# Low-rank projections read straight from PSUM, reordered gate banks, a direct state cast, and four more turned chunks on VectorE in a two-layer hybrid decoder

### Which function is being tuned?

```python
def hybrid_layer(x, ...):                       # twice, then a final rmsnorm
    h = rmsnorm(x, norm_g)
    proj = h @ w_in                             # 1024 -> A | z,x,B,C,dt | q_a 256, kv_a 128, k_rope 32, c_z 384
    y_a = a_b * conv3(a_c * a_h) * silu(a_z)
    y_b = ssd_branch(...)
    y_c = mla_branch(...)
    return x + concat([y_a, y_b, y_c]) @ w_out

def ssd_branch(...):                            # 6 heads of 64, 2 groups, state 128, 16 chunks of 128 tokens
    x, B, C = silu(conv4(x | B | C) + bias);  dt = softplus(dt + dt_bias)
    la = dt * -exp(a_log);  cs = cumsum(la) in each chunk
    for each chunk c:
        y = exp(cs) * (C @ state)                                  # "off"
          + ((C @ B.T) * tril(exp(cs_i - cs_j))) @ (x * dt)        # "diag"
          + x * d_skip
        state = exp(cs_last) * state + B.T @ (x * dt * exp(cs_last - cs))
    return rmsnorm_per_group(y * silu(z)) * g

def mla_branch(...):                            # low ranks, 6 heads
    q  = rmsnorm(q_a) @ w_qb;  kv = rmsnorm(kv_a) @ w_kvb
    rotary on q_rope and k_rope (angle = position * inv_freq)
    return causal_softmax_attention(q, k, v) * silu(c_z)
```

### What was edited?

Six edits. (1) In `lora` ScalarE squares q_a and kv_a straight from PSUM, and VectorE scales them straight from PSUM; the three copies to SBUF per block are gone. A bank is now free only when VectorE has scaled it, and k_rope is projected ahead of kv_a. (2) The 16 gate tiles use another order of banks; the first decay and score products move from ahead of them to between tiles 2 and 4, and the value tiles come with gate tiles 4 to 13. (3) In the scan `Sb` is computed as `Sf + PSUM` into bfloat16 ahead of the same sum into `Sf`. It waits for the chunk's "off" product. (4) GpSimd's decay of `Sf` waits for `S`. (5) Turned chunks 12 to 15 are copied out by VectorE: 12 to 14 behind the chunk loop, 15 in the first step of attention. (6) The rotary table is built on 128 partitions of 1024 positions, not on 64 of 2048.

```diff
-            return (3, 7, 5, 1, 0, 2)[i % 6] if i < 12 else (7, 3, 5, 2)[i - 12]
+            return (5, 2, 3, 7, 6, 1, 0, 5, 2, 3, 1, 0, 7, 5, 2, 3)[i]
-        by_vector = (1, 3, 5, 7, 9, 11)
+        by_vector = (1, 3, 5, 7, 9, 11, 12, 13, 14, 15)
...
 (TensorE, ssd)
-                        on.wait_ge(*y_dve.at(l, c - 1, "Sb"))
+                        on.wait_ge(*y_dve.at(l, c - 1, "y1" if c >= 2 else "Sb"))
...
 (TensorE, lora)
-                        on.wait_ge(*c_act.at(l, tb - 2, "q1"))
+                        on.wait_ge(*c_dve.at(l, tb - 2, "q1"))
...
-                        on.wait_ge(*c_act.at(l, tb - 1, "kv"))
-                    proj(3, s, 256, 128, tb).then_inc(*c_mm.did(l, tb, 2))
-                    if tb >= 1:
                         on.wait_ge(*c_dve.at(l, tb - 1, "e"))
                     proj(5, s, 384, 64, tb).then_inc(*c_mm.did(l, tb, 3))
                     if tb >= 1:
-                        on.wait_ge(*cn_act.at(l, tb - 1, "kvln"))
+                        on.wait_ge(*c_dve.at(l, tb - 1, "kv"))
+                    proj(3, s, 256, 128, tb).then_inc(*c_mm.did(l, tb, 2))
...
-                on.wait_ge(*rows_ok.at(l))
-                on.wait_ge(*c_act.at(l, 2, "q1"))
-                decays(l, 0)
-                on.wait_ge(*cn_act.at(l, 3, "kvln"))
-                group_scores(l, 0)
                 for i in range(16):
                     if i == 0:
-                        on.wait_ge(*c_act.at(l, 3, "kv"))
+                        on.wait_ge(*c_dve.at(l, 3, "e"))
                     if i == 1:
-                        on.wait_ge(*c_act.at(l, 3, "q1"))
+                        on.wait_ge(*cn_act.at(l, 3, "qln"))
                     if i == 2:
-                        on.wait_ge(*c_dve.at(l, 3, "e"))
+                        on.wait_ge(*cn_act.at(l, 3, "kvln"))
+                        group_scores(l, 0)
+                        on.wait_ge(*c_dve.at(l, 3, "kv"))
                     if i == 3:
+                        on.wait_ge(*rows_ok.at(l))
+                        decays(l, 0)
+                    if i == 4:
                         decays(l, 1)
+                    if i == 5:
                         on.wait_ge(*dl_ok.at(l, 1))
...
-                    if 2 <= i < 12:
-                        kt = i - 2
+                    if 4 <= i < 14:
+                        kt = i - 4
...
 (ScalarE, lora)
                     for kc in range(2):
                         on.wait_ge(*c_mm.at(l, tb, kc))
-                        act.activation(out=MC["qar"][:, kc * 512:(kc + 1) * 512], in_=ps[q[kc]][:, :],
-                                       func=AF.Copy).then_inc(*c_act.did(l, tb, "q%d" % kc))
-                        on.wait_ge(*c_act.at(l, tb, "q%d" % kc))
-                        act.activation(out=MC["sq%d" % kc], in_=MC["qar"][:, kc * 512:(kc + 1) * 512],
+                        act.activation(out=MC["sq%d" % kc], in_=ps[q[kc]][:, :],
                                        func=AF.Square).then_inc(*c_act.did(l, tb, "sq%d" % kc))
                     on.wait_ge(*c_mm.at(l, tb, 2))
-                    act.activation(out=MC["kvr"], in_=ps[3][:, :], func=AF.Copy).then_inc(*c_act.did(l, tb, "kv"))
-                    on.wait_ge(*c_act.at(l, tb, "kv"))
-                    act.activation(out=MC["sq2"], in_=MC["kvr"], func=AF.Square).then_inc(*c_act.did(l, tb, "sq2"))
+                    act.activation(out=MC["sq2"], in_=ps[3][:, :], func=AF.Square).then_inc(*c_act.did(l, tb, "sq2"))
...
 (VectorE, lora)
-                                                 in0=MC["qar"][:, kc * 512:(kc + 1) * 512], scalar=VC(l, V_QNG + kc), in1=MC["c"],
+                                                 in0=ps[q[kc]][:, :], scalar=VC(l, V_QNG + kc), in1=MC["c"],
...
-                    dve.scalar_tensor_tensor(out=kvn[:, tb * 512:(tb + 1) * 512], in0=MC["kvr"], ...
+                    dve.scalar_tensor_tensor(out=kvn[:, tb * 512:(tb + 1) * 512], in0=ps[3][:, :], ...
...
 (VectorE, ssd)
                     on.wait_ge(*ssd_mm.at(l, c, "S"))
+                    if c == 0:
+                        dve.tensor_copy(out=Sb, in_=ps[7][:, 0:384]).then_inc(*y_dve.did(l, c, "Sb"))
                     if c >= 1:
                         on.wait_ge(*sm_ok.at(l, c))
+                        on.wait_ge(*ssd_mm.at(l, c, "off"))
+                        if c < 15:
+                            dve.tensor_tensor(out=Sb, in0=Sf, in1=ps[7][:, 0:384], op=ALU.add).then_inc(*y_dve.did(l, c, "Sb"))
                         dve.tensor_tensor(out=Sf, in0=Sf, in1=ps[7][:, 0:384], op=ALU.add).then_inc(*y_dve.did(l, c, "S"))
-                        on.wait_ge(*ssd_mm.at(l, c, "off"))
...
-                    if c < 15:
-                        on.wait_ge(*y_dve.at(l, c, "S"))
-                        dve.tensor_copy(out=Sb, in_=Sf).then_inc(*y_dve.did(l, c, "Sb"))
                     if c - 4 in by_vector:
-                        ...
+                        out(l, c - 4)
...
+                for c in (12, 13, 14):
+                    out(l, c)
...
 (GpSimd, ssd)
                     if c < 15:
-                        on.wait_ge(*y_dve.at(l, c, "Sb"))
+                        on.wait_ge(*y_dve.at(l, c, "S"))
                         pool.tensor_tensor(out=h6(Sf), in0=h6(Sf), in1=b6(SM["cdb"], c + 1), op=ALU.mult).then_inc(*sm_ok.did(l, c + 1))
...
 (VectorE, rotary table: [64, 2048] operands become [128, 1024])
-                d, q = RP["d"][0:64, :], RP["i"][0:64, :].bitcast(I32)
-                rr = rope[0:64, :]
+                d, rr = RP["d"], RP["t"]
+                q = rr.bitcast(I32)
```

More of the change, by code:

```diff
@@ L169, in build @@
         MC = layout(("rope", F32, S_LEN), ("qan", BF16, 2 * S_LEN), ("kvn", BF16, S_LEN), ("KT", BF16, S_LEN),
-                    ("qar", F32, 1024), ("kvr", F32, 512), ("c", F32, 512), ("d", F32, 512),
+                    ("-", F32, 1536), ("c", F32, 512), ("d", F32, 512),
                     ("sq0", BF16, 512), ("sq1", BF16, 512), ("sq2", BF16, 512), ("e", F32, 512), ("g", F32, 512))
         AST = yT[:, 4 * S_LEN:8 * S_LEN].bitcast(F32)
-        RP = {"d": yT[:, 2 * S_LEN:4 * S_LEN].bitcast(F32), "i": yT[:, 4 * S_LEN:6 * S_LEN].bitcast(F32)}
+        RP = {"d": yT[:, 2 * S_LEN:3 * S_LEN].bitcast(F32), "t": yT[:, 3 * S_LEN:4 * S_LEN].bitcast(F32)}
         MC2 = layout(("o", F32, 256), ("ytok", BF16, 16 * 128), off=3 * S_LEN)
@@ L588, in ssd @@
                     if c == 0:
+                        on.wait_ge(*cz_act.at(l, 11))
                         decays(l, 2)
@@ L669, in lora @@
                     if i == 9:
-                        on.wait_ge(*c_dve.at(l, 3, "kv"))
+                        on.wait_ge(*cz_act.at(l, 4))
                     if i >= 10:
@@ L680, in side_free @@
                 if n == 6:
-                    on.wait_ge(*yb_ok.at(l, 14))
+                    on.wait_ge(*yv_ok.at(l, 14))
             def prep(l, x):
@@ L721, in pv @@
                     if p == 2:
-                        on.wait_ge(*yb_ok.at(l, 15))
+                        on.wait_ge(*yv_ok.at(l, 15))
                     for kt, q0, c0 in parts:
@@ L733, in attention @@
                         pv(p)
-                        on.wait_ge(*yb_ok.at(l, 13))
+                        on.wait_ge(*yv_ok.at(l, 13))
                         on.wait_ge(*v_act.at(l, 15))
@@ L904, in ssd @@
             def ssd(l):
-                for c in range(19):
+                for c in range(18):
                     k = c - 1
@@ L942, in lora @@
                     q = (0, 1) if tb % 2 == 0 else (6, 7)
+                    for kc in range(2):
+                        on.wait_ge(*c_mm.at(l, tb, kc))
+                        act.activation(out=MC["sq%d" % kc], in_=ps[q[kc]][:, :],
+                                       func=AF.Square).then_inc(*c_act.did(l, tb, "sq%d" % kc))
+                    on.wait_ge(*c_mm.at(l, tb, 2))
+                    act.activation(out=MC["sq2"], in_=ps[3][:, :], func=AF.Square).then_inc(*c_act.did(l, tb, "sq2"))
                     if tb >= 1:
                         on.wait_ge(*c_dve.at(l, tb - 1, "kv"))
-                        on.wait_ge(*cn_mm.at(l, tb - 1, "kv"))
-                    for kc in range(2):
-                        on.wait_ge(*c_mm.at(l, tb, kc))
-                        act.activation(out=MC["qar"][:, kc * 512:(kc + 1) * 512], in_=ps[q[kc]][:, :],
-                                       func=AF.Copy).then_inc(*c_act.did(l, tb, "q%d" % kc))
-                        on.wait_ge(*c_act.at(l, tb, "q%d" % kc))
-                        act.activation(out=MC["sq%d" % kc], in_=MC["qar"][:, kc * 512:(kc + 1) * 512],
-                                       func=AF.Square).then_inc(*c_act.did(l, tb, "sq%d" % kc))
-                    on.wait_ge(*c_mm.at(l, tb, 2))
-                    act.activation(out=MC["kvr"], in_=ps[3][:, :], func=AF.Copy).then_inc(*c_act.did(l, tb, "kv"))
-                    on.wait_ge(*c_act.at(l, tb, "kv"))
```

(45 more changed lines are left out.)

### Where does the old version spend its time?

The page is one execution under the profiler, slowest core; times in us unless marked ns, Lnnn a source line. Parts: engine busy times, 40 slices in busy tenths (PEclk is TensorE's granted clock), DMA queues, the critical chain, the costliest instruction groups (busy, mean ns, idle before and its releaser), DMA issues.

```text
span 914.1 us, 17727 instructions; the slowest of 8 cores (907.1 to 914.1 us)
## 1 busy us (share of the span) xinstructions
PE 805.8 (88%) x5847; PEld 444.1 (49%) x5938; DVE 587.2 (64%) x896; ACT 589.8 (65%) x1038; POOL 247.9 (27%) x266
## 2 busy tenths in 40 slices
PE   3889999988886799999999999998888688998994
PEld 1344455534554466664445445543455455666442
DVE  2499677665589356544868477767478835554497
ACT  3681387765478999993431148776548898898333
POOL 0010000058498200005610000007858710000560
PEclk9899999999968899999999999999986789999998
DMA  8983203200000395007970220220000069200045
GB/s 223 304 162 37 35 1 41 35 24 1 1 1 2 77 226 162 3 2 149 227 161 1 36 34 1 42 36 22 1 1 1 2 136 243 84 3 2 1 162 207
DMA packets 46306, 66.08 MB, mean 72 GB/s; under 512 B 5414, under 2 KB 23386, under 8 KB 46138
## 3 DMA queue, kind: packets, MB, share of 16 engines
q1 hardware_dynamic: 27210, 47.71, 17.5%
q0 software_dynamic: 18144, 16.89, 13.7%
q10 hardware_dynamic: 864, 0.35, 0.2%
HBM read 64.74 MB, written 17.45 MB: 90 GB/s over the span
## 4 chain that ended last, share of the span: by engine, by line
PE 64%; DVE 10%; issue 9%; ACT 9%; SPq 4%; POOL 2%; DMA 1%; DVEq 0%; ACTq 0%; POOLq 0%
PE psa L400 21%; PE psa L771 10%; PE psa L706 9%; PE psa L660 5%; PE psa L726 5%; PE psa L520 4%; SPq L1500 3%; PE psa L689 2%; ACT xn_sb L896 2%; DMA xT_sb<-xT 1%; DVE xn_sb L1251 1%; DVE xT_sb L1048 1%; PE psa L551 1%; PE psa L503 1%; PE psa L694 1%
## 5 line engine op out<-in xcount | busy, mean ns | idle before, releaser
L400 PE MATMUL psa<-xn_sb,ring 128*128 128x512 bf16 (+1 forms) x1085 | 245.3, 381 | 3.3 <-ACT scr_sb L848 1.8
L400 PEld LDWEIGHTS psa<-xn_sb,ring 128*128 128x128 bf16 (+1 forms) x1112 | 108.6, 99 | 129.5 <-issue 8.9
L896 ACT ACTIVATE xn_sb<-psa 128x1024 bf16<-128x1024 f32 (+2 forms) x160 | 138.3, 894 | 8.9 <-PE psa L726 4.6
L1342 POOL DMA_DIRECT2D ring<-w_in x12 | 10.7, 895 | 401.8 <-PE psa L400 252.7
L802 ACT ACTIVATE xn_sb<-xT_sb 128x512 bf16<-128x512 f32 x96 | 58.3, 626 | 78.8 <-DVE xT_sb L1306 72.0
L1094 DVE SCALAR_TENSOR_TENSOR scr_sb<-scr_sb,vec_sb 128x1024 f32<-128x1024 f32 x72 | 92.3, 1284 | 25.8 <-ACT scr_sb L848 20.8
L896 ACT ACTIVATE ring<-psa 128x1024 bf16<-128x1024 f32 (+1 forms) x80 | 71.5, 894 | 5.1 <-PE psa L726 2.6
L706 PE MATMUL psa<-xn_sb,scr_sb 128*128 128x512 bf16 (+3 forms) x226 | 64.4, 362 | 5.9 <-ACT xn_sb L896 2.2
L1051 DVE SCALAR_TENSOR_TENSOR xn_sb<-xT_sb,vec_sb,scr_sb 128x512 bf16<-128x512 f32 x64 | 48.2, 813 | 29.6 <-ACT scr_sb L811 29.5
L706 PE MATMUL psa<-xn_sb,ring 128*128 128x512 bf16 (+3 forms) x222 | 60.2, 343 | 6.7 <-DVE xn_sb L1251 3.1
L1306 DVE TENSOR_TENSOR xT_sb<-xT_sb,psa 128x512 f32<-128x512 f32 x64 | 42.9, 682 | 31.0 <-PE psa L771 31.0
(11 more groups left out here) (193 smaller groups left out, 1566.9 us busy)
## 6 DMA issues: line engine op xcount, KB each, us to landing
xT_sb<-xT SPq DMA_DIRECT2D x64, 256.0 KB, 12.8
x1T<-xT_sb SPq DMA_DIRECT2D x32, 256.0 KB, 8.0
xT_sb<-x1T SPq DMA_DIRECT2D x32, 256.0 KB, 15.6
outT<-xT_sb SPq DMA_DIRECT2D x32, 256.0 KB, 2.4
ring<-w_in POOLq DMA_DIRECT2D x6, 768.0 KB, 9.6
yT_sb<-w_in SPq DMA_DIRECT2D x8, 512.0 KB, 16.1
ring<-w_in POOLq DMA_DIRECT2D x4, 1024.0 KB, 18.7
ring<-w_out POOLq DMA_DIRECT2D x2, 1024.0 KB, 21.8
```

Source lines behind the costliest of these rows:

```text
L400: ins = pe.matmul(ps[psi][0:m, :], lhsT=W(s, kc, c0, m), rhs=XN(tb, kc), start=kc == 0, stop=kc == 7)
L896: act.activation(out=PT(p)[:, 0:w], in_=psa[:, scores_in(p):scores_in(p) + w], func=AF.Exp, scale=scale).then_inc(*p_act.did(l, p))
```

### How long did it take before?

| what | value |
|---|---|
| time, median of 3 runs | 913.87 us (912.09 to 915.77) |
| the profiled execution's own time | 916.39 us |
| its span, slowest core (core 4) | 914.1 us |
| spans of the eight cores | 907.1 to 914.1 us |
| TensorE busy | 805.8 us, 88% |
| VectorE busy | 587.2 us, 64% |
| ScalarE busy | 589.8 us, 65% |
| GpSimd busy | 247.9 us, 27% |
| chain that ended last | PE 64%, DVE 10%, issue 9%, ACT 9% |

### Did it help?

The edit saved 1.6% of the run time.

| what | before | after |
|---|---|---|
| time, median of 4 runs | 914.82 us | 899.17 us |
| median of the 3 runs that the ratio uses | 913.87 us | 899.16 us |
| ratio after / before | | 0.9838 (95% interval 0.9807 to 0.987) |
| spans of the eight cores | 907.1 to 914.1 us | 890.8 to 897.6 us |

What follows compares the result with a forecast made beforehand. The prediction took TensorE to set the pace except in the low ranks and the scan, where VectorE and ScalarE are near their limit. Savings of 8 + 6 = 14 us off 913.9 gave 900 us, range 890 to 908.

Steps and rivals of the forecast that it cites:

- the two main terms: Low ranks with the start of the gate tiles, 8 us for two layers, and the scan, 6 us for two layers.
- TensorE ends its last projection at 211.68 us: Low ranks: TensorE then idles until the gate tiles start at 217.69 us, while ScalarE copies, squares and forms two logarithms.
- a gap of 6.0 us of which 4 go: Low ranks, ahead of the gate tiles: dropping ScalarE's copies saves 4 of 6.0 us, 8 us for two layers.
- Wait per block of 0.8 us and at tile 2 of 1 us: Low ranks: last square still delays each block about 0.8 us; gate tile 2 waits about 1 us for bank 3.
- Scan, 6 us for two layers: Scan: cheaper cast and earlier decay, capped by a nearly full ScalarE, save 3 us a layer.
- the cast's replacement: Scan chunks: a 0.74 us cast becomes a sum of about 0.55, saving 0.19 us a chunk, 3 us a layer.
- the earlier decay: Scan: GpSimd's decay starts right behind the second sum, taking most of the state sum's 3.4 us wait.
- ScalarE caps the scan: Scan chunks: ScalarE, busy 52.1 of 61 us and almost full, limits the gain; 3 us a layer taken.
- the copy-outs count in the tail only: Scan tail: ScalarE loses twelve copies of 0.37 us, 4.4 us a layer, only there, where VectorE has room.
- Rotary table worth nothing: Rotary build: it runs beside branch A, so its change was given no gain.
- The way to a slower kernel: Held banks and the "off" wait lose 16 + 9 us against 14 gained, 925 us; slower by over 0.5%: 0.03.
- The wait for the "off" product: Scan, in the slower case: the sum's new wait lengthens each of 30 chunks by 0.3 us, 9 us lost.

### Why was the prediction right, and where its steps were not?

The forecast was 900 us (890 to 908) and the time is 899.2. The total was right. Under it the two main terms have the right direction and nearly the right size, but the sums that led to them name the wrong places, and errors cancel: that the total is right within 1 us is in part luck.

**Main cause.** The kernel gained 14.7 us (913.9 to 899.2). The low ranks and their gate tiles gave 9.6 of them by the trace (65.9 to 59.8 us in layer 0, 63.4 to 59.8 in layer 1). With ScalarE's copies of q_a and kv_a put back alone, 2.6 us a layer were lost and the kernel took 903.8 us; with only the first decay and score products put back ahead of the gates, 0.6 us a layer and 900.6 us; with both, 3.5 us a layer on cores whose clock did not dip, and 907.4 us. So 8.3 us of the gain hang on these two edits, and most of that on the copies. With the scan's part undone instead, the kernel took 905.4 us (902.4 to 906.7), so that part gave 6.2. The two sum to 14.5 us. What both edits leave of the low ranks' gain, 2.5 us, lies in layer 0: there the old wait ahead of the gates was followed by 3.4 us at half clock on every core (gate tiles 27.3 us against 26.0 in layer 1, without it), and the low ranks took 1.1 us longer than in layer 1, for a reason that no run isolates. The new order of the projections, of the banks and of the value tiles, which stayed in the run with both edits undone, was worth 0.1 us in layer 1 (63.3 against 63.4).

**"TensorE ends its last projection at 211.68 us", a gap of 6.0 us of which 4 go: misread.** The piece of the chain holds 24 matmuls and a block has 32; the rows of that line show the last one starting at 213.1 us. The hole was 4.2 us in layer 0 and 3.3 in layer 1, and 2.1 to 3.0 us of it went, not 4. The missing part came from inside the blocks, which the sum left out: in the kernel before TensorE's projections stood still for 0.6, 2.2 and 2.5 us behind the first three blocks of layer 0, and now for 1.05 each. In the old kernel's trace this is a loop: the copies had one SBUF buffer, so they waited for VectorE's scaling (13.5 us of ScalarE's idle time), and the scaling, with two SBUF inputs, took up to 1.31 us while GpSimd worked. From PSUM it takes 0.75 us always. This agrees with the Trainium skill, SBUF — State Buffer, "Who interferes with whom": an instruction of VectorE with two SBUF inputs contends with GpSimd's reads, one with a single SBUF input does not. The loop is not all of it. With the copies back and the other edits kept, ScalarE waited 11.8 us for VectorE again, but the three waits of TensorE were 1.8 us each, and what they grew by is one copy with its signal, 0.72 us.

**The half clock in layer 0: not in the sum.** It gave about 1.3 us in the gate tiles that the forecast did not count. It came behind the longest holes ahead of the gates. In the kernel before, layer 0, behind 4.0 to 4.2 us, all eight cores had it. With copies and products both put back, the hole was 3.6 us in both layers (nine short products in it), and each core had the dip once, three in layer 0 and five in layer 1. Behind holes of 1.2 us (changed), 1.9 us (copies alone), 2.9 us (products alone) and 3.3 us (kernel before, layer 1) it did not come in the gate tiles. The same hole brought it in one layer and not in the other, so the hole alone does not decide it; what does stays open.

**Wait per block of 0.8 us and at tile 2 of 1 us: right, and too large.** The last norm product of a block starts 0.84 us behind its last projection, and the next block 1.05 us behind it (core 1). Tile 2 lost 0.4 us on the slowest core.

**Scan, 6 us for two layers: right, about 6 measured, by another split.** The chunks gave 2.0 to 2.4 us a layer, and the tail and attention the rest. The forecast gave the cast's replacement 0.19 us a chunk and the earlier decay most of 3.4 us. Here its step on the decay failed: putting the decay one instruction later left the time alone (898.8 us) and made the chunks 0.4 and 0.2 us longer, so starting right behind the sum was worth that at most. By elimination the cast is left. It took 0.35 us when alone and up to 1.12 us beside GpSimd, 0.68 in the mean on core 1, stood in front of the decay, and now a steady 0.55 us sum stands in its place. An estimate from these two means is 15 times 0.13 us, 2.0 us a layer. Its part in length and its part in holding the decay back were not separated. The same section of the Trainium skill names casts among the operations that can take the pair of ports shared with GpSimd; the spread of the cast agrees with it.

**TensorE's clock in the scan: a rival for part of this that the forecast did not name.** TensorE ran at half clock for 19.4 us of layer 0's 16 chunks in the kernel before and for 10.8 in the changed one (median of the cores). The chunks are longer on cores with more of it: with both edits of the low ranks undone, layer 1's took 50.7 us with 23.4 us at half clock and 49.1 us with 10.4. At like half-clock time (10.8 and 10.2 us) the old scan code took 51.0 us and the new 49.3, so 1.7 us of a layer's gain are there without the clock. The 0.3 to 0.7 us above that may be the clock's. Whether the clock stayed up because of the new code was not tested.

**ScalarE caps the scan, the copy-outs count in the tail only: the cap was wrong, the tail right.** With copy-outs 12 to 15 back on ScalarE the chunks were unchanged, and the tail lost 0.4 to 0.6 us a layer. Attention was 0.6 and 1.5 us longer too, and the kernel took 902.4 us, in one run. These copies stand beside the softmax exponentials on ScalarE, but attention alone varies by up to 1.2 us between kernels that leave them on VectorE, so that cost is not shown. The forecast's 4.4 us a layer for twelve such copies is also high: 30 of them, which overlap, kept ScalarE busy for 8.8 us, which makes 3.5 for twelve.

**Rotary table worth nothing: nothing speaks against it.** The stretch that holds it took 104.8 and 105.0 us. It was not put back alone.

**The way to a slower kernel did not come about.** Banks held until VectorE has scaled them stalled no block, since the scaling from PSUM is short. The wait for the "off" product is there, 2.4 us in five waits over both layers, where 9 us would have been needed.

### What carries over to other kernels?

When a copy out of PSUM exists only to free the bank, look at who frees the copy: here a single SBUF buffer tied ScalarE to VectorE and was tighter than the bank, and the copy itself cost TensorE 0.7 us a block. Where GpSimd works at the same time, try a PSUM operand for VectorE: here it kept a scaling at 0.75 us that took up to 1.31 otherwise. Compare the granted clock of two stretches before their difference is put down to code. Before reading an end of work from a piece of a chain, count its instructions; a piece ends where the next releaser takes over and not where the engine's work ends.

### What did the runs show of the hardware?

- A scaling of 128x512 by VectorE took 0.745 to 1.314 us with two SBUF inputs and 0.741 to 0.752 us with one of them in PSUM, in the same place of the kernel. The long ones were those with GpSimd at work beside them.
- A 128x384 float32 to bfloat16 cast from SBUF to SBUF took 0.35 us at best and 1.12 us at worst; the sum with a PSUM operand that replaces it took 0.54 to 0.56. The Trainium skill, VectorE: DVE Perf Modes, "Mode 2×_2P", lets an operation with a single SBUF source use both read ports for one tensor; the 0.35 us beside the 0.55 agrees with it.
- With the same code, TensorE's clock fell to half (1.2 GHz of 2.4) for 3.4 us behind a hole of 3.6 us, in which only nine short products ran, on three cores in layer 0 and on the other five in layer 1. Each dip made the gate tiles 1.6 us longer, and the scan behind it ran more of its time at half clock (0.77 of full speed granted against 0.89 in layer 1).
